# Two more landing places for weight chunks during attention

### What does this kernel compute?

```python
h = x @ w_in                                   # cq 512, ckv 512, k_rope 64
cq, ckv = rms_norm(cq, q_norm), rms_norm(ckv, kv_norm)
q, kv = cq @ w_uq, ckv @ w_ukv                 # per head: nope 128 + rope 64; nope 128 + v 128
p = softmax(causal(q @ k.T * scale))
y = (p @ v).reshape(B, S, HEADS * 128) @ w_o
h = layer_norm(ALPHA * x + y, ln_g[0], ln_b[0])
h = layer_norm(ALPHA * h + square(relu(h @ mlp_w1)) @ mlp_w2, ln_g[1], ln_b[1])
```

### What does the change do?

The rooms of two tensors become landing places while attention ends: that of the transposed probabilities (`area_x + 10 KB`, before a landing place only after the heads had been transposed) and that of the high natural keys (`area_k`). To free the first one early, the rows of the heads move to a tensor of their own, `head_rows`, in a room of the rotary keys. The room at `area_k` takes one chunk alone, the fourth of `w_o` (chunk 30, `HELD`), which is now issued behind chunk 39. The two places freed by the scores rank ahead of those freed later, so that they get chunks 35 and 36. The order of splits and products stays as it was. `split_to_parts` renumbers the turns of the parts with the same outcome.

```diff
+HELD = C_WO + 3
+HELD_AFTER = C_WO + 12
+ORDER = [n for n in range(N_CHUNKS) if n != HELD]
+ORDER.insert(ORDER.index(HELD_AFTER) + 1, HELD)
...
-def take_turns(n_items, slots, spares, skipped=()):
+def take_turns(order, slots, spares, fixed):
...
+    for m, n in enumerate(order):
+        b = fixed[n] if n in fixed else min((b for b in range(len(newest)) if m <= last[b]), key=lambda b: newest[b])
+        places[n] = (b, taken[b])
+        newest[b], taken[b] = m, n
...
-        rows = at("rows", area_x + 10 * KB, [P, 2, COLS])
+        rows, head_rows = at("rows", area_x + 10 * KB, [P, 2, COLS]), at("head_rows", area_k + 32 * KB, [P, 2, 2 * P])
...
-        attended_at, headed_at, projected_at = C_UV + 1, C_WO + 1, C_UP + 1
-        spares = ((area_k + 16 * KB, (scored, TT), attended_at, C_UP - 1),
-                  (area_k + 24 * KB, (scored, TT), attended_at, C_UP - 1),
+        scored_at, attended_at, headed_at, projected_at = C_UV, C_UV + 1, C_WO + 1, C_UP + 1
+        held_place = SLOTS
+        spares = ((area_k, (attended, TT), N_CHUNKS, C_UV),
+                  (area_k + 16 * KB, (scored, TT), scored_at, C_UP - 1),
+                  (area_k + 24 * KB, (scored, TT), scored_at, C_UP - 1),
                   (area_t + 10 * KB, (used, 2 * C_UV), C_UV - 1, N_CHUNKS),
                   (area_x + 2 * KB, (transposed, TT), attended_at, N_CHUNKS),
+                  (area_x + 10 * KB, (attended, TT - 1), attended_at, N_CHUNKS),
                   (area_k + 8 * KB, (attended, TT), attended_at, C_UP - 1),
-                  (area_x + 10 * KB, (uv_folded, 4), headed_at, N_CHUNKS),
...
-            for n in range(2, N_CHUNKS):
+            for n in ORDER[2:]:
...
-                kept = rows[:, g % 2, 0:2 * P].rearrange("p (c n) -> p c n", c=2)
+                kept = head_rows[:, g % 2, :].rearrange("p (c n) -> p c n", c=2)
...
-                    last = pe.transpose(bank[:, g % 2, P * c:P * c + P], rows[:, g % 2, P * c:P * c + P], ident)
+                    last = pe.transpose(bank[:, g % 2, P * c:P * c + P], head_rows[:, g % 2, P * c:P * c + P], ident)
```

More of the change, by code:

```diff
@@ L57 @@
 PARTS = 4
-SPLIT_IN_TWO = (0, 1, N_CHUNKS - 1)
+HELD = C_WO + 3
+HELD_AFTER = C_WO + 12
+ORDER = [n for n in range(N_CHUNKS) if n != HELD]
+ORDER.insert(ORDER.index(HELD_AFTER) + 1, HELD)
 K_ORDER = (0, 1, 2, 3, 8, 9, 10, 11, 4, 5, 6, 7, 12, 13, 14, 15)
@@ L84, in end_of @@
     return 2 * n + 2
-def take_turns(n_items, slots, spares, skipped=()):
+def take_turns(order, slots, spares, fixed):
     newest = [slot - slots for slot in range(slots)] + [after for after, _ in spares]
[L93 to L101, removed]
+    last = [len(order)] * slots + [until for _, until in spares]
+    taken, places = [None] * len(newest), {}
+    for m, n in enumerate(order):
+        b = fixed[n] if n in fixed else min((b for b in range(len(newest)) if m <= last[b]), key=lambda b: newest[b])
+        places[n] = (b, taken[b])
+        newest[b], taken[b] = m, n
     return places
@@ L262, in mla_mlp_program @@
                   (area_own, (used, 2 * C_UP), projected_at, N_CHUNKS))
-        places = take_turns(N_CHUNKS, SLOTS, [(after, until) for _, _, after, until in spares])
+        places = take_turns(ORDER, SLOTS, [(after, until) for _, _, after, until in spares], {HELD: held_place})
         spare_raw = [at(f"spare{i}", offset, [P, CHUNK]) for i, (offset, _, _, _) in enumerate(spares)]
@@ L273, in landed @@
             b = places[n][0]
-            return raw_loaded[b], sum(16 for m in range(2, n + 1) if places[m][0] == b)
+            return raw_loaded[b], sum(16 for m in ORDER[2:ORDER.index(n) + 1] if places[m][0] == b)
         keys_end, queries_end = UNIT_OF["kv", 15], UNIT_OF["kv", 13]
@@ L278, in mla_mlp_program @@
                  (area_q + 8 * KB, queries_end), (area_q + 16 * KB, queries_end), (area_q + 24 * KB, queries_end))
-        unit_places = take_turns(2 * N_CHUNKS, PARTS, [(-PARTS, until) for _, until in early], (UNIT_OF["x", 0], UNIT_OF["x", 1]))
+        split_to_parts = [u for u in range(2 * N_CHUNKS) if u not in (UNIT_OF["x", 0], UNIT_OF["x", 1])]
+        unit_places = take_turns(split_to_parts, PARTS, [(-PARTS, until - 2) for _, until in early], {})
+        for i in range(2):
+            unit_places[UNIT_OF["x", i]] = (None, None)
         early_parts = [at(f"early_parts{i}", offset, [P, 2, UNIT], f32r) for i, (offset, _) in enumerate(early)]
```

### What did one profiled run look like?

The page is one execution under the profiler, slowest core; times in us unless marked ns, Lnnn a source line. Parts: engine busy times, 40 slices in busy tenths (PEclk is TensorE's granted clock), DMA queues, the critical chain, the costliest instruction groups (busy, mean ns, idle before and its releaser), DMA issues.

```text
span 595.3 us, 6154 instructions; the slowest of 8 cores (591.0 to 595.3 us)
## 1 busy us (share of the span) xinstructions
PE 497.9 (84%) x2176; PEld 353.8 (59%) x2176; DVE 476.5 (80%) x542; ACT 423.5 (71%) x543; POOL 1.2 (0%) x6
## 2 busy tenths in 40 slices
PE   4799997989899928888888888888999997777783
PEld 3588885789886616655655555565566554445442
DVE  2668667776489977888988989889699988678786
ACT  3567777664598867787787777878698966566672
POOL 0000000000000000000000000000000000000000
PEclk9999999999899977999999999999899999899998
DMA  8999999421979999999999999999999999999961
GB/s 222 334 343 344 343 342 297 137 80 51 301 257 328 341 346 342 342 336 325 343 341 345 344 339 326 346 343 342 343 336 334 341 340 346 339 335 343 337 236 38
DMA packets 25670, 180.85 MB, mean 304 GB/s; under 512 B 2852, under 2 KB 2852, under 8 KB 4136
## 3 DMA queue, kind: packets, MB, share of 16 engines
q1 hardware_dynamic: 25640, 180.47, 90.0%
HBM read 179.93 MB, written 0.52 MB: 303 GB/s over the span
## 4 chain that ended last, share of the span: by engine, by line
PE 35%; DVE 31%; DMA 20%; ACT 10%; issue 4%; SPq 0%; ACTq 0%
DVE parts L697 24%; DMA raw<-w_down 11%; PE bank L1023 9%; ACT parts L376 7%; PE bank L1024 7%; PE bank L1041 6%; DMA spare<-w_down 5%; DMA raw<-w_q 3%; PE bank L1296 2%; PE bank L1012 2%; PE bank L1014 2%; PE bank L1013 2%; PE bank L1048 1%; PE bank L1031 1%; DVE hid_t L969 1%
## 5 line engine op out<-in xcount | busy, mean ns | idle before, releaser
L697 DVE TENSOR_TENSOR parts<-raw,parts 128x1024 fp32r<-128x1024 f32 x205 | 240.5, 1220 | 51.2 <-ACT parts L376 50.9
L376 ACT ACTIVATE parts<-raw 128x1024 fp32r<-128x1024 f32 x205 | 206.3, 1051 | 48.2 <-DMA raw<-w_down 23.9
L697 DVE TENSOR_TENSOR parts<-spare,parts 128x1024 fp32r<-128x1024 f32 x110 | 129.5, 1219 | 17.2 <-ACT parts L376 17.1
L1023 PE MATMUL bank<-parts,hid_t 128*128 128x512 f32 x256 | 114.8, 448 | 26.3 <-DVE parts L697 25.7
L1023 PE MATMUL bank<-parts,h_t 128*128 128x512 f32 x256 | 113.1, 442 | 27.8 <-DVE parts L697 24.8
L376 ACT ACTIVATE parts<-spare 128x1024 fp32r<-128x1024 f32 x110 | 111.8, 1052 | 18.8 <-DMA spare<-w_down 11.3
L1024 PE MATMUL bank<-parts,hid_t 128*128 128x512 f32 x256 | 102.7, 401 | 0.0
L1024 PE MATMUL bank<-parts,h_t 128*128 128x512 f32 x256 | 102.1, 399 | 0.0
L1023 PEld LDWEIGHTS bank<-parts,hid_t 128*128 128x128 f32 x256 | 49.1, 192 | 76.2 <-DVE parts L697 62.3
L1023 PEld LDWEIGHTS bank<-parts,h_t 128*128 128x128 f32 x256 | 48.9, 191 | 71.5 <-DVE parts L697 55.4
L1024 PEld LDWEIGHTS bank<-parts,hid_t 128*128 128x128 f32 x256 | 49.5, 193 | 6.6
(11 more groups left out here) (179 smaller groups left out, 546.8 us busy)
## 6 DMA issues: line engine op xcount, KB each, us to landing
raw<-w_down SPq DMA_DIRECT2D x41, 1024.0 KB, 29.6
raw<-w_up SPq DMA_DIRECT2D x36, 1024.0 KB, 17.5
spare<-w_up SPq DMA_DIRECT2D x28, 1024.0 KB, 18.3
spare<-w_down SPq DMA_DIRECT2D x22, 1024.0 KB, 30.6
raw<-w_o SPq DMA_DIRECT2D x11, 1024.0 KB, 7.0
raw<-w_kv SPq DMA_DIRECT2D x7, 1024.0 KB, 22.2
raw<-w_uq SPq DMA_DIRECT2D x6, 1024.0 KB, 23.1
spare<-w_o SPq DMA_DIRECT2D x5, 1024.0 KB, 10.8
```

The lines of the kernel that those rows point to most:

```text
L376: act.activation(high, landed_cols, ACT.Copy).then_inc(hi_made, 1)
L697: dve.tensor_tensor(low, landed_cols, high.bitcast(f32), ALU.subtract).then_inc(lo_made, 1)
L1023: pe.matmul(bank[:, b, :], left(x[:, k, :, :]), hi(u)[:, cols], start=start and i == 0, stop=False, skip_group_check=True)
```

### How fast was the old version?

| what | value |
|---|---|
| time, median of 3 runs | 595.76 us (595.42 to 597.35) |
| the profiled execution: its time; span of its slowest core | 597.12 us; 595.3 us |
| spans of the 8 cores | 591.0 to 595.3 us |
| busy share of the span | PE 84%, DVE 80%, ACT 71% |
| bytes moved; mean rate | 180.85 MB; 304 GB/s |
| chain that ended last, by engine | PE 35%, DVE 31%, DMA 20%, ACT 10%, issue 4% |
| `raw<-w_up` transfers issued from 196 to 250 us, time to land | 13.4 / 18.3 / 22.9 us (min / median / max) |
| issue to landing, median | `raw<-w_o` 7.0, `raw<-w_up` 17.5, `raw<-w_down` 29.6 us |

### What did the forecast say?

The prediction took the last quarter to wait for DMA bytes: 595.8 us, less 6.1 us for two chunks moved into the idle stretch, plus 0.6 us for a gap, gives 590.3 us, range 588.8 to 594.3 us.

### Faster or slower?

Faster: a run takes 0.71% less time than it did.

The changed kernel takes 591.75 us (591.59 to 592.10, 4 runs) against 595.64 us (595.42 to 597.35, 4 runs) for the kernel before on the same chip. The ratio is 0.9929, with a 95% interval of 0.9910 to 0.9948. That is 3.9 us faster, 3.1 to 5.4 us by the interval; 5.3 us were forecast, near the edge of the interval.

What follows compares the result with a forecast made beforehand.

Steps and rivals of the forecast that it cites:

- The end waits for bytes: In the last quarter the chain of waits ends in long DMA pieces, so bytes moved earlier come off the end.
- Two chunks more in the idle stretch, 6.1 us: During attention, by about 164 us, the queue has moved two chunks more, at 3.07 us each: 6.1 us gained.
- The gap in the pause, 0.6 us: In the first LayerNorm's pause, 214.9 to 233.31 us, the queue stays just short of empty; 0.6 us given back.
- The arithmetic meets the transfers later: Compute between 240 and 450 us runs ahead of DMA, so it only meets the transfers some 15 us later.
- The slower ways: Held chunk issued near 154 us, or denser traffic during attention, delays the output projection: about 598 us; chance of slower 0.05.

### Why was the prediction right, and where its size was off?

**The main cause.** The change is 3.9 us faster because the DMA engines move two chunks more between 120 and 180 us: 217.8 instead of 182.0 GB/s on the mean of the cores, 2.15 MB or 6.3 us at 341 GB/s. Of that, 2.5 us are lost near 235 us, where the queue now runs empty (285.4 instead of 342.2 GB/s from 230 to 245 us). The times at which the chunks have landed say the same: on the mean of the cores chunk 62 lands 6.7 us sooner than before, chunk 169, near the end, 4.7 us sooner.

**The end waits for bytes.** Right. After both kernels the last transfer of the chain ends 15.6 to 16.0 us ahead of the end on every core. When the changed kernel issued two chunks fewer ahead of 235 us, it took 6.6 us more, give or take some 2 us (ratio 1.0011 instead of 0.9901, on different chips), for 5.4 us of bytes missed from 230 to 245 us. Its chunks landed 6.8 us behind at chunk 64 and 7.2 us behind at chunk 169.

**Two chunks more in the idle stretch, 6.1 us.** Right; the rates give 6.3 us. The change has two parts. Ranking the places of the scores first, alone, started two transfers 5.5 us earlier and left the time at 0.9996 of the kernel before (0.9964 to 1.0029): the queue stops again at the next wait, and no more chunks have landed by the time the value projection frees slots. With only one of the two new places, about one chunk more was moved (0.91 MB), at 0.9973 of the time, an interval that just reaches 1. The forecast had chunks 35 and 36 go out soon after 130 us; it was 139.4 us, and that cost nothing, since two chunks still fit ahead of 145 us.

**The gap in the pause, 0.6 us.** This is the term that was mis-sized: it measured 2.5 us by the rates and about 2 us by the landing times. The pause is the stretch of the first LayerNorm in which no place comes free. The forecast said that transfers issued around it took at least 13.4 us to land, so that 6.1 us less leaves the queue just short of empty. Its own difference is 7.3 us, and that is near empty only with the time of the transfer itself taken off, which it did not name. And the 13.4 us are of core 6 and of the fixed slots, while the first two transfers issued as the pause ends go to spare places. The next lines are the time to land (min, median, max) of these two before the change, first on core 6, then on core 4.

```profile
DMA to landing us min/median/max: 12.8/13.0/13.2
```

```profile
DMA to landing us min/median/max: 10.3/10.5/10.7
```

The core makes most of the difference: the fixed slots from 196 to 250 us took at least 13.4 us on core 6 and 10.7 us on core 4. On the eight cores the first of the two took 8.7 to 12.8 us, so core 6 was the one with the most to spare. The next line is core 4 after the change.

```profile
DMA to landing us min/median/max: 5.7/7.0/8.2
```

A transfer that finds the queue empty needs a time of its own. The next line is of the kernel before on core 4, the fixed slots between 160 and 170 us, where the queue had little ahead of it.

```profile
DMA to landing us min/median/max: 5.4/6.0/6.6
```

So the slack in the pause was about 10.3 - 5.4 = 4.9 us on core 4, and a lead of 6.1 us used it up: chunk 63 took 5.7 us there after the change, so it found the queue empty or nearly so. The size does not follow from this. By the difference 1.2 us would be lost, and between chunks 62 and 68 the eight cores lost 0.3 to 5.2 us of their lead. The queue also stayed short after the hole: the rate was 308.5 and 318.1 GB/s from 245 to 250 and 250 to 255 us, against 348.0 and 341.8 GB/s before. Why the cores differ so much stays open.

The forecast also had chunk 62 wait for the same split as before. In fact it found the room of the core's own rows. It is chunk 63 that waits, for the split of chunk 47, as it did before, and it goes out at about the same time (235.97 against 235.55 us on core 4). One chunk more is issued ahead of the pause and the first one behind it goes out later, which about cancel.

**What the runs leave open.** Filling the hole with one more landing place brought the rate back to 336.6 GB/s, but the time was 0.9906 and 0.9913 of the kernel before in two runs, and the changed kernel was at 0.9901 beside the second. The hole was worth only 1.5 us in bytes there, less than the intervals (0.9880 to 0.9921 and 0.9875 to 0.9950) resolve. The landing times show what the run times do not: with the hole filled, the lead over the kernel before with the same extra place was 6.3 us at chunk 62 and 7.1 us at chunk 169, so none was lost. That a hole there costs time is shown by deepening it; that filling it saves time is not shown.

**The arithmetic meets the transfers later.** Right in kind. On core 4 the first long DMA piece of the chain begins at 501.0 us instead of 470.1 us, 31 us later, where some 15 us were forecast. A piece is some 33 us long, so this start moves by whole pieces, and on core 5 it did not move (469.3 and 469.0 us). Nothing hangs on it, as the end still follows the bytes.

**The slower ways.** The held chunk is not seen to delay anything: on core 4 it landed at 164.5 us and was rounded from 176.2 us on, and DVE and PE are busy as long as before from 180 to 230 us (43.55 and 35.87 us on core 4 in both kernels).

### What carries over to other kernels?

Where the end follows the last bytes, count idle microseconds of the DMA engines over the whole span: a new landing place is worth up to a chunk's time if it lets one more chunk go in an idle stretch, and an earlier start with nothing behind it moved no more bytes here. Then ask where the longer lead will meet the next stretch in which no place is freed: on every core, compare the lead with the time to land of the first transfer issued after it, less the time that a transfer needs with an empty queue. A lead beyond that difference was a sign that the queue would empty there; it did not tell how much would be lost.

### What did the runs show of the hardware?

A 1 MB transfer that found little ahead of it took 5.4 to 6.6 us from issue to landing on core 4 before the change; after it, chunk 63 took 4.8 to 6.4 us on the eight cores. In a full queue a chunk passes every 3.07 us (1.049 MB at 341 GB/s). The Trainium skill, "SBUF — State Buffer", section "The DMA setup-cost knee", states a fixed cost of about 2 us per transfer, mostly until completion; an estimate by its fit is 2 + 1.049 MB / 436 GB/s = 4.4 us, and the measured 4.8 us and more decides here.

Chips differ in what their DMA engines sustain: 339 GB/s as the mean of the cores from 245 to 400 us on the first, 334 to 337 GB/s in the runs on three others, and the same kernel takes 595.6 us on the first and 604 us on the others. As an estimate, the rates account for most of that: 180.85 MB take 533.5 us at 339 GB/s and 539.9 us at 335 GB/s. The kernel before itself was not traced on the other chips.
